# A two-layer decoder trunk on eight cores: another order at the openings of its two phases

### What is the reference?

```python
for i in range(2):                                  # two layers
    hn = rmsnorm(h, norm_g[i])
    if i == 0:
        a_bg, a_cg, a_x, a_z, b_val, b_gate, b_z = split(hn @ w_in_even)
        y_a = a_bg * causal_conv3(a_cg * a_x) * silu(a_z)
        glu = b_val * sigmoid(b_gate)
        y_b = silu(layernorm(causal_conv31(glu) + bias)) * silu(b_z)
        out = concat(y_a, y_b) @ w_out_even
    else:
        u, z = split(hn @ w_in_odd)
        out = (pool_map(window_means(u) - u) * pool_scale * silu(z)) @ w_out_odd
    h = h + out
    h = h + (p[i] @ ple_proj[i]) * sigmoid(h @ ple_gate[i])
y = rmsnorm(h, final_norm_g)                        # prompt and samples, with their states
```

### What was edited?

The second phase starts with the two sample projections, one of unit 2 and only then the norm of unit 1; the samples' convolutions come later, and the squares and norm of unit 3 come ahead of unit 2's first convolution. In the second phase's gates the samples go first, and their norm is woven into the rest of that block instead of the next. The loads of x for unit 3 are issued after the sixth gate of unit 1 instead of the eighth, ahead of two weight pieces. The fifth weight load of the first phase waits until the copy for the second convolution chunk has landed. GpSimd's subtraction is queued one chunk ahead.

```diff
--- before.py
+++ after.py
@@ -103,9 +103,9 @@
         else:
             q = lambda text: seq(text, a=a, b=b, S=S)
             nb = norm(a - 1, 2)
-            P += q("FS0 XCS0 FS1 XCS1") + [("N", a - 1, 2)] + q("Fa0 XCa0 CS0") + nb[:4] + [("YS", a - 1, 0)]
-            P += q("Fa1 XCa1") + nb[4:] + [("YS", a - 1, 1)] + q("CS1 FS2 XCS2 Ca0") + [("X", b, n) for n in range(4)] + [("N", b, 0)] + norm(b, 0)
-            P += q("Fa2 XCa2 Ca1 CS2 Fb0 XCb0 Ca2 Fb1 XCb1 Aa0 Cb0 FS3 XCS3 AS0 Cb1 Fa3 XCa3 Ab0 CS3 Fb2 XCb2 Ca3 Fb3 XCb3")
+            P += q("FS0 XCS0 FS1 XCS1 Fa0") + [("N", a - 1, 2)] + nb[:4] + [("YS", a - 1, 0)]
+            P += q("Fa1") + nb[4:] + [("YS", a - 1, 1)] + q("CS0 XCa0 CS1 XCa1 FS2") + [("X", b, n) for n in range(4)] + q("Fa2") + [("N", b, 0)] + norm(b, 0)
+            P += q("Ca0 XCS2 Ca1 XCa2 Fb0 CS2 XCb0 Ca2 Fb1 XCb1 Aa0 Cb0 FS3 XCS3 AS0 Cb1 Fa3 XCa3 Ab0 CS3 Fb2 XCb2 Ca3 Fb3 XCb3")
             P += q("Aa1 Cb2 AS1 Cb3") + [("ST", a, 0), ("ST", S, 0), ("ST", b, 0)]
             P += q("Bb1 Ya0 ADb1 Ba2 Ya1 ADa2 BS2 YS0 ADS2 Bb2 Ya2 ADb2 YS1 Ba3 Ya3 ADa3 YS2 YS3 AS3 Bb3 Yb0 ADb3")
             first = 1
@@ -115,14 +115,18 @@
             one = lambda u: [(st, u, (l, c)) for c in range(2 if u == S else 8)]
             return one(a) + (one(S) if s else []), one(b)
 
+        def samples_first(ga, i):
+
+            return ga[8:] + ga[:2] + [("N", S, i)] + weave(ga[2:8], norm(S, i))
+
         oa, ob = block("O", 0)
         ga, gb = block("G", 0)
 
         yb = ys(b, *range(first, 4))
         P += oa[:1] + yb[:2] + oa[1:2] + yb[2:] + oa[2:]
-        P += ob + ([("SB", S, 0)] if more else []) + ga
+        P += ob + ([("SB", S, 0)] if more else []) + (samples_first(ga, 1) if s else ga)
         n = 1 if s else 2
-        P += gb[:n] + [("N", a, 1)] + ([("N", S, 1)] if s else []) + weave(gb[n:], norm(a, 1), norm(S, 1) if s else [])
+        P += gb[:n] + [("N", a, 1)] + weave(gb[n:], norm(a, 1))
         m = lambda u, *cs: [("M", u, c) for c in cs]
         P += [("UH", a, 0), ("U4", a, 0), ("N", b, 1)] + [("Z", a, c) for c in range(4)] + [("PL", a, 1)] + norm(b, 1)
         P += [("U", S, 0), ("Z", S, 0)] if s else []
@@ -145,7 +149,7 @@
             nx = norm(a + 2, 0)
             P += gb[:2] + [("N", a, 2)] + norm(a, 2) + gb[2:5] + nx[:3] + gb[5:6] + nx[3:6] + gb[6:7] + nx[6:] + gb[7:]
         else:
-            P += ob + ga + gb[:1] + [("N", a, 2), ("N", S, 2)] + weave(gb[1:], norm(a, 2)) + norm(S, 2) + [("N", b, 2)] + norm(b, 2)
+            P += ob + samples_first(ga, 2) + gb[:1] + [("N", a, 2)] + weave(gb[1:], norm(a, 2)) + [("N", b, 2)] + norm(b, 2)
     return P
 
 
@@ -447,18 +451,21 @@
         st, u, i = it
         if st == "P0":
             sp_plan += [("x", 0, 0), ("PB",), ("x", 0, 1), ("cst",), ("w4",), ("x", 1, 0), ("x", 1, 1), ("PA",)]
+        if it == ("G", 1, (1, 5)):
+
+            pool_plan += [("x", 3, h) for h in range(4)]
         pool_plan += [("w", n + NSLOT) for n in range(len(loads) - NSLOT) if wlast[n] == it]
         pool_plan += [("ws", n + NSMALL) for n in range(len(sloads) - NSMALL) if slast[n] == it]
         if st == "Y":
-            pool_plan.append(("xc", it))
+
+            n, phase = y_no[it], [y for y in y_no if units[y[1]].phase == units[u].phase]
+            first = y_no[phase[0]]
+            pool_plan += [("xc", y) for y in phase if y_no[y] == n + 1 or n == first == y_no[y]]
         if it == ("A", 0, 0):
             pool_plan += [("ws", n) for n in range(NSMALL)] + [("p", 0, 0), ("p", 1, 0)]
         if it == ("O", 0, (0, 0)):
             pool_plan += [("stb",), ("p", S, 0)]
             sp_plan += [("x", S, 0), ("sta",)]
-        if it == ("G", 1, (1, 7)):
-
-            pool_plan += [("x", 3, h) for h in range(4)]
         if st == "G" and u != S and i[1] == 7:
             if i[0] == 0:
                 pool_plan.append(("p", u, 1))
@@ -1179,6 +1186,8 @@
                 w.landed("x", 0, n)
             if n == 3:
                 w.landed("x", 1, 1)
+            if n == 4:
+                w.landed("x4", 0, 1)
             src = wts[OFFS[name]:OFFS[name] + 128 * size].rearrange("(p n) -> p n", p=128)
             e.dma_start(out=ring[n % NSLOT][:], in_=src).then_inc(sem, 16)
         elif d[0] == "ws":
```

### Where does the old version spend its time?

How to read it: one execution, slowest core, us unless ns; L and a number is a source line. 1 busy time by engine, 2 the same in 40 slices (tenths; PEclk the granted TensorE clock), 3 DMA queues, 4 the chain that set the end, 5 groups by cost and what they waited for, 6 DMA issues and landing times.

```text
span 748.3 us, 12268 instructions; the slowest of 8 cores (741.2 to 748.3 us)
## 1 busy us (share of the span) xinstructions
PE 685.8 (92%) x4080; PEld 322.1 (43%) x4080; DVE 432.6 (58%) x709; ACT 323.9 (43%) x526; POOL 86.6 (12%) x138
## 2 busy tenths in 40 slices
PE   2879999979999999999489999998999999999991
PEld 0324444434444444445134544553545454555540
DVE  1532234785677775378344333488655889763667
ACT  4513235335464332755344323533646542323462
POOL 1120001241020100102100000222101100100000
PEclk9989999989999999999779999999999999999996
DMA  8996783344272547618984567337233706471006
GB/s 171 209 196 116 144 157 61 57 90 86 42 116 41 112 73 181 113 15 167 261 217 71 136 107 147 57 57 168 45 69 52 119 10 145 36 137 29 2 1 253
DMA packets 38572, 79.87 MB, mean 107 GB/s; under 512 B 5072, under 2 KB 19024, under 8 KB 38480
## 3 DMA queue, kind: packets, MB, share of 16 engines
q0 software_dynamic: 16416, 47.82, 37.7%
q1 hardware_dynamic: 21040, 29.18, 14.4%
q10 hardware_dynamic: 1056, 2.10, 0.8%
HBM read 103.56 MB, written 11.08 MB: 153 GB/s over the span
## 4 chain that ended last, share of the span: by engine, by line
PE 74%; DMA 10%; DVE 9%; issue 3%; ACT 2%; SPq 1%; DVEq 0%; ACTq 0%; POOLq 0%
PE bank L724 14%; PE bank L704 14%; PE bank L675 13%; PE bank L745 12%; PE bank L649 7%; DMA X<-glu 4%; PE bank L718 3%; PE bank L665 3%; PE bank L734 3%; DMA big<-xp 3%; PE bank L761 2%; PE bank L624 2%; DVE hbf L987 2%; DMA X<-glus 1%; DVE big L987 1%
## 5 line engine op out<-in xcount | busy, mean ns | idle before, releaser
L704 PE MATMUL bank<-ycat,ring 128*128 128x512 bf16 x512 | 114.7, 385 | 7.2 <-DVE ycat L932 4.3
L724 PE MATMUL bank<-hbf,ring 128*128 128x512 bf16 x512 | 120.9, 379 | 0.0
L675 PE MATMUL bank<-hbf,ring 128*128 128x512 bf16 x512 | 113.1, 381 | 0.0
L1183 POOL DMA_DIRECT2D ring<-wts x76 | 41.0, 542 | 469.5 <-PE bank L675 117.8
L745 PE MATMUL bank<-hbf,ring 128*128 128x512 bf16 x384 | 84.5, 379 | 0.0
L704 PEld LDWEIGHTS bank<-ycat,ring 128*128 128x128 bf16 x512 | 50.3, 99 | 69.9 <-issue 13.0
L675 PEld LDWEIGHTS bank<-hbf,ring 128*128 128x128 bf16 x512 | 49.8, 98 | 61.7 <-issue 3.2
L724 PEld LDWEIGHTS bank<-hbf,ring 128*128 128x128 bf16 x512 | 49.9, 98 | 59.2
L1074 DVE SCALAR_TENSOR_TENSOR dts<-et,bank 128x512 f32<-128x512 f32 x68 | 46.5, 684 | 44.1 <-ACT et L884 32.6
L789 ACT ACTIVATE hbf<-big 128x512 bf16<-128x512 f32 x64 | 39.7, 629 | 67.3 <-DVE big L947 67.2
L947 DVE TENSOR_TENSOR big<-bank,big 128x512 f32<-128x512 f32 x64 | 42.9, 687 | 40.7 <-PE bank L704 40.7
(11 more groups left out here) (146 smaller groups left out, 745.2 us busy)
## 6 DMA issues: line engine op xcount, KB each, us to landing
ring<-wts POOLq DMA_DIRECT2D x76, 512.0 KB, 6.9
X<-glu SPq DMA_DIRECT2D x64, 135.0 KB, 6.5
big<-xp SPq DMA_DIRECT2D x6, 1024.0 KB, 10.7
y_p<-big SPq DMA_DIRECT2D x8, 512.0 KB, 5.0
small<-wts POOLq DMA_DIRECT2D x24, 128.0 KB, 8.0
X<-glus SPq DMA_DIRECT2D x16, 152.0 KB, 6.5
pT<-pp POOLq DMA_DIRECT2D x8, 256.0 KB, 6.9
big<-xp POOLq DMA_DIRECT2D x4, 512.0 KB, 11.7
```

Of the source, the lines that this page charges most:

```text
L675: ins = pe.matmul(out, lhsT=wv[n // 2][:, k, col:col + 128], rhs=b.hbf[:, k, 0:T], start=(k == 0), stop=(k == 7))
L704: ins = pe.matmul(out, lhsT=wv[c // 2][:, k, c0:c0 + 128], rhs=b.ycat[:, k, 0:T], start=(n == 0), stop=(n == 7))
L724: ins = pe.matmul(out, lhsT=wv[c // 2][:, k, c0:c0 + 128], rhs=b.hbf[:, k, 0:T], start=(k == 0), stop=(k == 7))
L1183: e.dma_start(out=ring[n % NSLOT][:], in_=src).then_inc(sem, 16)
```

### What were the times without the change?

| what | value |
|---|---|
| median of three runs | 749.08 us (747.87 to 749.4) |
| profiled execution | 749.92 us, span 748.3 us on the slowest core |
| TensorE (PE) busy | 685.8 us, 92% of the span |
| VectorE (DVE), ScalarE (ACT), GpSimd (POOL) busy | 432.6, 323.9, 86.6 us |
| chain that ended last | 74% PE, 10% DMA, 9% DVE |

### What happened to the run time?

The edit hardly moved the run time (-0.45%).

The changed kernel takes 745.65 us (median of six runs) beside 749.75 us for the kernel before, run in turns with it: a ratio of 0.9955, 95% interval 0.9937 to 0.9974. By the ratio it is faster by 3.4 us (1.9 to 4.7), where 15 us were forecast. Ratios here are of fast runs alone, while the medians are over all runs, a few of which were longer, with cores at a lower granted clock.

The account below looks back on a forecast made before the run. TensorE was taken to bound the kernel almost everywhere, but to wait for copies and other engines where the change acts. Gains of 6 + 7 + 0.7 + 1.2 + 0.3 = 15 us led from 749.1 to 734 us, between 728 and 741.

Parts of the forecast that it names:

- the hold: First phase, second convolution: with the fifth weight piece held back, the 3.94 us copy wait and low clock go, about 6 us.
- The second opening: Start of second phase: projection and norm done before the samples' copy lands near 375 us, squares no longer behind a convolution; 7 us.
- Queueing GpSimd ahead: GpSimd's centring one chunk ahead: moves its work from one collision with VectorE to another, 0.3 us gain.
- Samples first: Second phase's gates: norm out of the woven loop ends a 0.67 us wait; 1.2 us of VectorE work leaves the end.
- X ahead of the two pieces: Strongest way to slower: samples' copy delayed 6 us, held pieces stall first mixer 12 us more; 752 us; slower at 0.03.

### Why was the prediction wrong?

The forecast was 734 us, 15 us less than before; the kernel took 745.65 us, 3.4 us less by the ratio of 0.9955.

**The main cause: the hold costs time, and 6 us were booked for it as a gain.** The fifth weight load of the first phase was held back until the copy for the second convolution had landed. The step that failed was: the copy lands in time, its wait of 3.94 us and the low clock behind it go, about 6 us, and "the held pieces are needed later and should still come in time". The copy did land in time, and TensorE waited for no weight piece. But the next copy was late, and the sum had nothing for it: the third convolution waits 3.5 to 6.7 us on all eight cores. Put into the kernel before alone, the hold makes it 757.86 us, a ratio of 1.0079, 6 us slower. With the hold taken out of the changed kernel alone, it took 740.66 us, a ratio of 0.9847 instead of 0.9955: 11.5 us of gain beside the kernel before, where 9 us had been booked for the other changes together.

The mechanism is throughput. In this opening the DMA engines are the scarce thing: their share from 36 to 47 us was 1.05 before, with the transfers moving 183 GB/s. GpSimd issues its loads in order, so the hold on the fifth kept back every load behind it. On the changed kernel's slowest core the share over these 11 us was 0.61. The idle part, (1.05 - 0.61) x 11 = 4.8 us of the DMA engines' time, was not won back: the held loads were issued from 41 us on and fell on the next copy, and TensorE waited 5.74 us for it. With the sixth load held too, until that copy had landed, the wait moved to the fourth convolution (2.2 to 6.5 us on every core) and the kernel took 745.36 us. In these runs a hold only chose which copy was late. The Trainium skill, DMA: Bandwidth & Descriptors, section "Issuing engines are not separate DMA queues", says that transfers started by ScalarE, SyncE or GpSimd end up on the same 16 DMA engines and interleave there; the traces agree, since TensorE waited 5.74 us for the copy that SyncE issues when GpSimd's held pieces fell on it. How the waits of all cores add up to the time of the slowest one isn't traced to the end: without the hold the stretch with these convolutions is 4.5 us shorter in the mean over the cores, and 1.7 us on the slowest ones.

**The wait was read from one core.** The prediction read the trace of the slowest core, and the sum took its 3.94 us as the kernel's. In the kernel before, only three cores waited 2.9 to 4.2 us there; one waited 0.5 us and four not at all. So even a hold without any cost could have gained 6 us on three cores only, and would have left the time to the other ones, whose spans were up to 746.1 us beside the slowest core's 748.3. The three had begun this stretch at 37.0 to 38.0 us, the four without a wait at 35.4 to 36.6; why they were late isn't shown.

**The second opening gave less than was forecast.** There a projection was put ahead of the wait for the samples' copies. From the landing of the first of these near 375 us the prediction counted 27 us of work up to the end of a convolution that had ended at 409.4 us, a gain of 7 us. The wait of 2.52 us for squares went, but 30.6 us passed (374.13 to 404.68 us). Before, the second samples' copy had landed behind a projection of 6.99 us, which lay between the two convolutions of the samples:

```profile
376.19 6.99 PE L649 MATMUL bank<-hbf,ring 128*128 128x512 bf16 x24
383.11 0.69 PE L665 MATMUL bank<-X,W 128*32 128x128 bf16 x32
```

That projection now lies ahead of the first one, so TensorE waited 3.56 us for the second copy as well, and ran on at the low clock (24 small matmuls in 2.74 us, which took 1.51 us later on; the granted clock was 0.50 from 374 to 382 us). That wait was missing from the sum. That the first copy landed near 375 us is in part luck: the second phase began 2.4 us earlier than before (348.68 us), and the copy landed 25.5 us into it instead of 24.1. On the slowest cores the stretch from the samples' projection to the first mixer went from 63.4 to 61.1 us, in the mean over the eight from 64.6 to 60.3. On the slowest core 3.0 us came back in the next stretch: a copy that landed late cost 2.11 us where it had cost 0.38 us, and the convolution behind it ran in 3.19 instead of 1.91 us.

```profile
461.76 3.19 PE L672 MATMUL bank<-X,W 128*32 128x512 bf16 x32 [2.11 <-DMA X<-glu]
```

With the old order put back alone, the kernel took 749.17 us at a ratio of 0.9971, beside the changed kernel's 0.9955: a difference that is not clear of the noise.

**Queueing GpSimd ahead was booked ten times too small.** It was booked at 0.3 us, as a collision with VectorE that only moves, and is worth 3.4 us: with GpSimd's subtraction queued as before, the kernel stands at a ratio of 1.0. Before, two GpSimd subtractions stood queued behind weight loads and ran from 152.94 us for 2.49 us; VectorE's multiply started at 153.04 us and took 2.95 us instead of 0.68. The output projection hung on this multiply (slowest core, GpSimd, VectorE, TensorE):

```profile
152.94 2.49 POOL L1275 TENSOR_TENSOR X<-big,lnm 128x512 f32<-128x512 f32 x2
...
153.04 2.95 DVE L932 TENSOR_TENSOR ycat<-et,szb 128x512 bf16<-128x512 f32 x1 [1.13 <-ACT et L863]
...
156.14 28.70 PE L704 MATMUL bank<-ycat,ring 128*128 128x512 bf16 x121 [4.27 <-DVE ycat L932]
```

The Trainium skill, SBUF — State Buffer, section "SBUF: two separate sides", says that VectorE and GpSimd share one pair of ports as an exclusive lock, which a VectorE instruction with two SBUF inputs needs against a GpSimd instruction that reads SBUF, and that the loser blocks fully; the trace agrees, as the multiply's two inputs and the subtractions' lie in SBUF and the 2.95 us are close to the 2.4 us that were left of the subtractions and the multiply's own 0.68. Queued one chunk ahead, one of the two subtractions runs before the loads. The other now falls on a small VectorE copy, which takes 1.27 us instead of 0.15, but TensorE doesn't wait for that one. So the collision did move, as the prediction said; what it left out is that the old one stood in TensorE's way and the new one doesn't:

```profile
154.16 0.69 DVE L939 TENSOR_TENSOR ycat<-et,szb 128x512 bf16<-128x512 f32 x1 [1.14 <-ACT et L870]
...
154.72 1.29 POOL L1284 TENSOR_TENSOR X<-big,lnm 128x512 f32<-128x512 f32 x1
...
154.77 1.27 DVE L1044 COPY cxe<-ha 128x2 f32<-128x2 f32 x1
...
155.00 13.76 PE L711 MATMUL bank<-ycat,ring 128*128 128x512 bf16 x63 [1.51 <-DVE ycat L939]
```

The clock was left out too: after 4.27 us of idleness the next stretch of 4 us ran at the lower of the two levels,

```profile
156.00:160.00 4.00, 3.86 (x10) 1.46 (x11) 2.97 (x6) 0.72 (x1) 0.00 (x0) 0.50 1.04 209
```

and after 1.51 us, in the changed kernel, at the full one:

```profile
155.00:159.00 4.00, 4.00 (x19) 1.92 (x20) 3.15 (x5) 0.72 (x1) 1.01 (x1) 1.00 0.97 157
```

(Stretches of the slowest cores; the granted clock is the third number from the end.) 2.8 us less of waiting and less time at half the clock, with a little more at the next stalls, make the first output projection 34.6 to 30.4 us; the second one follows with 1.2 us.

**Samples first was right in size.** In the second phase's gates the samples go first and their norm is done earlier. 0.7 and 1.2 us were booked; from the second phase's first gates to the end the slowest cores went from 204.1 to 201.9 us, 2.2 us, of which 1.0 us came by the projection behind the first gates, where a wait of 0.67 us is gone, and the rest at the end. It was not run alone.

**X ahead of the two pieces makes no difference that was measured.** The earlier loads of x for unit 3 were feared as the way to a slower kernel; with them put back alone, behind the two weight pieces, the changed kernel took 747.31 us at a ratio of 0.9942, beside 0.9955.

### What carries over to other kernels?

Before a load is held back so that another transfer goes faster, look at the share of the DMA engines in that stretch: here they were full, the hold left them idle in part, and the same bytes delayed the next copy on every core. Read a wait on all cores before it goes into a sum: the time is that of the slowest core, and when a wait on three of eight goes, another core may be the slowest one. Where TensorE waits for a chain, count the low clock behind the wait too, and look for GpSimd work that runs beside the chain's VectorE instruction.

### What did the runs show of the hardware?

A stall of TensorE can cost more than its length: after 4.27 us of idleness the granted clock was 0.50 for the next 4 us, after 1.51 us it was 1.00. A 128x512 VectorE multiply took 2.95 us instead of 0.68 us beside two GpSimd subtractions. In the kernel before, the eight cores, with the same program, differ in the same opening by up to 6.5 us (73.9 to 80.4 us), for a reason that no run here shows. A hold of the weight loads took the DMA share from 1.05 to 0.61 for 11 us, and TensorE waited 5.74 us for the copy that came next.
